# A fused trunk layer: the first group's merge, residual and selection stages run in two passes, tile 0 alone first, and later groups' layer norm is made inside the selection stage ahead

**Profiler page.** The page is one execution under the profiler, slowest core; times in us unless marked ns, Lnnn a source line. Parts: engine busy times, 40 slices in busy tenths (PEclk is TensorE's granted clock), DMA queues, the critical chain, the costliest instruction groups (busy, mean ns, idle before and its releaser), DMA issues.

```text
span 4631.0 us, 46600 instructions
## 1 busy us (share of the span) xinstructions
PE 3422.0 (74%) x16090; PEld 1694.6 (37%) x16090; DVE 2767.4 (60%) x6603; ACT 933.4 (20%) x2008; POOL 2399.4 (52%) x2391
## 2 busy tenths in 40 slices
PE   7988989778979879696999789798763333433455
PEld 4555755445535534253444345443320000000000
DVE  3343411789867744677776767554787667664420
ACT  3552310124522210012444423100110000000000
POOL 0000000134476656555777666555567777777775
PEclk9998999889989889898999999899875555555566
DMA  8774442577799999999999899899999999999998
GB/s 312 272 270 182 170 159 86 210 289 272 262 366 360 360 355 413 380 392 373 384 401 390 324 367 363 347 381 418 350 370 419 419 405 419 420 400 420 420 420 331
DMA packets 445320, 1580.59 MB, mean 341 GB/s; under 512 B 48328, under 2 KB 87624, under 8 KB 434720
## 3 DMA queue, kind: packets, MB, share of 16 engines
q0 software_dynamic: 342688, 1298.29, 71.5%
q1 hardware_dynamic: 100496, 277.67, 16.1%
q10 hardware_dynamic: 1904, 1.65, 0.1%
HBM read 1527.99 MB, written 49.43 MB: 341 GB/s over the span
## 4 chain that ended last, share of the span: by engine, by line
PE 42%; DMA 18%; DVE 17%; POOL 13%; issue 7%; ACT 3%; SPq 0%; ACTq 0%; DVEq 0%; POOLq 0%
DMA peer_v_ring<-in_peer_v,expertsT 11%; PE wide L1832 8%; POOL peer_v_ring L2429 7%; POOL peer_u_ring L2421 6%; PE wide L2133 5%; PE bank L2486 5%; DVE peer_u_ring L2587 4%; DMA peer_u_ring<-in_peer_u,experts 4%; PE wide L753 4%; PE wide L1404 3%; PE wide L1392 2%; PE wide L818 2%; PE bank L1832 2%; PE wide L763 1%; PE wide L799 1%
## 5 line engine op out<-in xcount | busy, mean ns | idle before, releaser
L2421 POOL DMA_INDIRECT peer_u_ring<-in_peer_u,experts x1089 | 1113.6, 1023 | 787.3 <-DVE peer_u_ring L2587 495.8
L2486 PE MATMUL bank<-peer_v_ring,peer_lone 128*32 128x512 f32 x4356 | 803.4, 813 | 820.7 <-DMA peer_v_ring<-in_peer_v,expertsT 741.8
L2429 POOL DMA_INDIRECT peer_v_ring<-in_peer_v,expertsT x1089 | 1105.5, 1015 | 444.0 <-issue 286.6
L2587 DVE SCALAR_TENSOR_TENSOR peer_u_ring<-peer_u_ring,wide 128x1024 f32<-128x1024 f32 x680 | 815.7, 1219 | 430.2 <-DMA peer_u_ring<-in_peer_u,experts 412.9
L2486 PEld LDWEIGHTS bank<-peer_v_ring,peer_lone 128*32 128x32 f32 x4356 | 108.9, 123 | 1367.8 <-issue 1329.2
L2587 DVE SCALAR_TENSOR_TENSOR peer_u_ring<-peer_u_ring,peer_h 128x1024 f32<-128x1024 f32 x409 | 491.3, 1220 | 25.9 <-SPq L274 16.3
L753 PE MATMUL wide<-hT,w_ring 128*128 128x384 f32 x768 | 269.5, 499 | 5.8 <-ACTq L274 3.0
L1404 PE MATMUL wide<-w_ring,hT 128*128 128x256 f32 x1152 | 267.6, 390 | 6.4 <-DVE gla_v L1729 6.4
L2133 PE MATMUL wide<-mT,w_ring 128*128 128x384 f32 x768 | 269.4, 501 | 3.3 <-DMA w_ring<-in_weights 3.3
L2390 POOL MEMSET peer_lone<- 128x1087 f32 x1 | 1.0, 1003 | 495.8 <-SPq L274 495.8
L1404 PEld LDWEIGHTS wide<-w_ring,hT 128*128 128x128 f32 x1152 | 221.0, 195 | 69.7 <-issue 39.3
(11 more groups left out here) (313 smaller groups left out, 4919.9 us busy)
## 6 DMA issues: line engine op xcount, KB each, us to landing
w_ring<-in_weights SPq DMA_DIRECT2D x312, 512.0 KB, 6.6
sb_kc<-in_kcT POOLq DMA_DIRECT2D x16, 2048.0 KB, 7.6
sb_vc<-in_vc POOLq DMA_DIRECT2D x16, 2048.0 KB, 8.7
peer_u_ring<-in_peer_u,experts POOLq DMA_INDIRECT x1089
peer_v_ring<-in_peer_v,expertsT POOLq DMA_INDIRECT x1089
mod_w<-in_w_ada SPq DMA_DIRECT2D x15, 1024.0 KB, 10.9
mod_w_later<-in_w_ada SPq DMA_DIRECT2D x9, 1024.0 KB, 7.9
scores<-sel_sc SPq DMA_DIRECT2D x6, 1024.0 KB, 8.8
```

The lines of the kernel that those rows point to most:

```text
L2421: pool.indirect_dma_start(buffer, None, K.A["peer_u"], bass.IndirectOffsetOnAxis(ap=K.ids_of[:, j % CHOSEN, k:k + 1], axis=0)).then_inc(lo ...
L2429: pool.indirect_dma_start(buffer, None, K.A["peer_v"], bass.IndirectOffsetOnAxis(ap=K.ids_of_turned[:, j % CHOSEN, t:t + 1], axis=0)).then ...
L2486: last = pe.matmul(self.F.psum[strip:strip + 32, :], self.lone[:, mark - at:mark - at + 32], self.buffer("v", m)[0][:, c * HALF:(c + 1) * ...
L2587: dve.scalar_tensor_tensor(u, u, 1.0, h2, ALU.mult, ALU.mult, accum_out=self.dots[:, j % 2, k:k + 1]).then_inc(self.dot_done, 1)
```

**Starting point.**

- time, median of 3 runs: 4625.03 us (4624.44 to 4628.85)
- the profiled execution, its own time: 4633.08 us
- its span in the trace: 4631.0 us
- granted TensorE clock, mean of the span: 0.824 of full speed
- busy: TensorE / VectorE / ScalarE / GpSimd: 3422.0 / 2767.4 / 933.4 / 2399.4 us
- moved by DMA: 1580.59 MB, mean 341 GB/s
- chain that ended last: PE 42%, DMA 18%, DVE 17%, POOL 13%, issue 7%, ACT 3%

**Reference program.**

```python
h  = layer_norm(x) * (1 + scale1) + shift1                # "norm"
# branch B: stick-breaking attention of h                  # "stick"
# branch A: gated linear attention of h                    # "gla"
mix = (sigmoid(gA) * (oA @ w_gla_proj) + sigmoid(gB) * (oB @ w_sb_proj)) @ w_o   # "mix", then "res"
x  = layer_norm(alpha * x + gate1 * mix, ln1_w, ln1_b)
h2 = layer_norm(x) * (1 + scale2) + shift2                # end of "res"
# retrieval (PEER), 8 heads, top 16 of 128 x 128 experts each: 128 experts per token
q  = (h2 @ peer_wq).reshape(n, 8, 2, 128)                 # "select"
s  = einsum('nhpd,hpkd->nhpk', q, peer_keys)
sc, ix = top_k(s, 16)
top, pos = top_k(all sums of sc[..., 0, :] and sc[..., 1, :], 16)
act = gelu(einsum('nhkd,nd->nhk', peer_u[eid], h2))       # gather of rows of peer_u, dots
f   = einsum('nhkd... , nhk', peer_v[eid], softmax(top) * act)   # gather of rows of peer_v, sums
x  = layer_norm(alpha * x + gate2 * f, ln2_w, ln2_b)
```

**Patch.** Norm, stick and gla stay as they are, for three tiles each time. For the first group, mix, res and select are gone through twice: for tile 0 alone, then for tiles 1 and 2. The weights of these three stages (56 chunks of 512 KB) are loaded once more for it. The retrieval's program may start its gathers in tile 0's selection, and its slots begin with the second pass: none in the first pass, slot 114 at the end of the second, then 370 and 754 as before. Tile 1's experts are now picked in the second pass's selection and no longer beside the slots. In tile 0's slots the gathers of `peer_u` go round 11 buffers, where they went round 14, because the sample tile's modulation rows now lie in the other three. For groups 2 and 3 the layer norm's input is loaded, and its VectorE work done in pieces, inside the selection ahead, in buffers of its own. The queries and keys of tile 0's selection lie in places of their own, so that `hT` lives on for the second pass.

```diff
--- before.py
+++ after.py
-NU, NV = 7, 7
+NU, NV, FIRST_RING = 7, 7, 11
...
 def grouped(spans):
-    out, first = [], 0
-    for n, (lo, hi, sample) in enumerate(spans):
-        out.append(Group(n, lo, hi, sample, first, P * first))
-        first += out[-1].nt
-    return out
...
-GROUPS = grouped(((0, 2, True), (2, 5, False), (5, 8, False)))
...
+    fronts, backs, stages, chunks = [], [], 0, 0
+    for (lo, hi, sample), parts in spans:
+        front = Group(len(fronts), lo, hi, sample, sum(g.nt for g in fronts), stages, chunks)
+        stages += FRONT
+        for lo, hi, sample in parts:
+            first = sum(g.nt for g in backs)
+            backs.append(Group(len(backs), lo, hi, sample, first, stages - FRONT, chunks, P * (first - front.first)))
+            stages += len(STAGES) - FRONT
+            chunks += BACK_CHUNKS
+        chunks += MIX_AT
+        fronts.append(front)
+    return fronts, backs, chunks
+GROUPS, BACKS, ALL_CHUNKS = grouped((((0, 2, True), ((0, 1, False), (1, 2, True))), ((2, 5, False), ((2, 5, False),)), ((5, 8, False), ((5, 8, False),))))
+RUNS = [(f, [b for b in BACKS if f.first <= b.first < f.first + f.nt]) for f in GROUPS]
 ORDER = [t for g in GROUPS for t in g.tiles]
+WEIGHTS = [c for _, backs in RUNS for c in (*range(MIX_AT), *(MIX_AT + c for _ in backs for c in range(BACK_CHUNKS)))]
+assert len(WEIGHTS) == ALL_CHUNKS
...
-        upto = min(CHUNKS * G.n + c + self.NW, CHUNKS * len(GROUPS))
+        upto = min(G.chunks + c + self.NW, ALL_CHUNKS)
...
-            sp.dma_start(self.w_ring[:, n % self.NW, :], self.A["weights"][n % CHUNKS]).then_inc(self.w_in[n % self.NW], 16)
+            sp.dma_start(self.w_ring[:, n % self.NW, :], self.A["weights"][WEIGHTS[n]]).then_inc(self.w_in[n % self.NW], 16)
...
-    for g in GROUPS:
-        units += [10.0] * 2
...
+    for g, backs in RUNS:
+        stage("norm", [10.0] * 2)
...
-        units += [2.6] * (2 * 4 * KC)
-        names += ["mix"] * (len(units) - len(names))
-        units += [2.7, 2.7, 2.7, 2.7, 2.0] * g.nt + [3.0] * 5
-        names += ["res"] * (len(units) - len(names))
-        units += [2.5] * (4 * PEER_HEADS) + [2.4] * 4
-        names += ["select"] * (len(units) - len(names))
-        marks.append(len(units))
-    chosen = 4 * PEER_HEADS + 4
-    out = [0] * (marks[0] - chosen) + [2 * max(0, n // 4 - 2) for n in range(chosen)]
...
+        for b in backs:
+            stage("mix", [2.6] * (2 * 4 * KC))
+            stage("res", [2.7, 2.7, 2.7, 2.7, 2.0] * b.nt + [3.0] * 5)
+            stage("select", [2.5] * (4 * PEER_HEADS) + [2.4] * 4)
+            marks.append(len(units))
+    out = [0] * marks[0]
     for n, here in enumerate(marks[:-1]):
         stop = marks[n + 1]
-        before, to = max(out[-1], SLOTS * GROUPS[n].first - MARGIN), SLOTS * GROUPS[n + 1].first - MARGIN
+        before, to = max(0, SLOTS * BACKS[n].first - MARGIN), SLOTS * BACKS[n + 1].first - MARGIN
         total, done = sum(units[here:stop]), 0.0
...
+        room = K.arena(K.stage_at + 4 * max(g.nt for g in GROUPS) * 2 * PEER_HEADS * NKEYS)
+        self.x_later = room.sb("norm_x_later", [P, nt, D])
+        room = K.arena(K.mT_at - 512)
+        self.small_later = room.sb("norm_stats_later", [P, nt, 2, 6]), room.sb("norm_mv_later", [P, nt, 2]), *(room.sb(f"norm_{n}_later", [P, nt]) for n in "vyt")
...
-        if G.n:
-            self.load(sp, G)
...
+    def normalised(self, dve, G):
...
+            dve.tensor_scalar(x[:, i, :], x[:, i, :], mv[:, i, 0:1], y[:, i:i + 1], ALU.subtract, ALU.mult).then_inc(self.ready, 1)
+            yield
...
+        if G.n == 0:
+            for _ in self.normalised(dve, G):
+                pass
...
-            for m, x in enumerate((K.hT, K.hT, self.oA, self.oB)):
+            for m, (x, at) in enumerate(((K.hT, G.at), (K.hT, G.at), (self.oA, 0), (self.oB, 0))):
                 bank = self.bank(G, j, m)
...
-                    last = pe.matmul(out[:, 0:G.T], w[:, k, :], x[:, k, 0:G.T], start=(k == 0), stop=(k == KC - 1))
+                    last = pe.matmul(out[:, 0:G.T], w[:, k, :], x[:, k, at:at + G.T], start=(k == 0), stop=(k == KC - 1))
                 last.then_inc(bank.full, 1)
...
         self.small = room.sb("res_stats", [P, 2, 6]), room.sb("res_mv", [P, 2]), *(room.sb("res_" + n, [P, 1]) for n in "vyt")
         room = K.early()
-        self.mods.append(room.sb("res_mods_s", [P, 3, D]))
-        self.first_mods, self.first_ln1, self.first_x = room.sb("res_first_mods", [P, 3, D]), room.sb("res_first_ln1", [P, 2 * D]), room.sb("res_first_x", [P, 2, D])
+        self.mods.append(Arena(K.nc, room.at + 4 * D * FIRST_RING, room.at + 4 * D * (NU + NV)).sb("res_mods_s", [P, 3, D]))
+        self.first_mods, self.first_ln1, self.first_x = room.sb("res_first_mods", [P, 3, D]), room.sb("res_first_ln1", [P, 2 * D]), room.sb("res_first_x", [P, 1, D])
...
         self.keysT = low.sb("sel_keysT", [P, 2 * PEER_HEADS, NKEYS])
         assert low.at <= K.mT_at
...
-        sp.dma_start(self.keysT[:, :, :], K.A["keysT"]).then_inc(self.const_in, 16)
+        sp.dma_start(self.keysT_of(G)[:, :, :], K.A["keysT"]).then_inc(self.const_in, 16)
...
+            if h == 0 and K.next_front(G):
+                K.norm.load(sp, K.next_front(G))
...
+        if G.nt > 1:
+            sp.wait_ge(self.sc_out, 16 * (self.later(G.first + G.nt - 1) + 1))
...
+        ahead = K.norm.normalised(dve, K.next_front(G)) if K.next_front(G) else iter(())
         for h in range(PEER_HEADS):
             pieces = self.choose(dve, G.first, h, self.sc[:, 0, 2 * h:2 * h + 2, :])
...
+            if h:
+                next(ahead, None)
...
-    IDS_AT = (18,) + (6,) * (TILES - 1)
+    WEIGH_AT, IDS_AT, END_AT, FIRST, SPAN = 2, 6, 9, 10, 116
...
-            users[n % (NU + NV) if n < SLOTS else n % NU].append(("u", n))
+            users[n % FIRST_RING if n < SLOTS else n % NU].append(("u", n))
...
-        pool.wait_ge(K.stage_done, 4 * K.stage(GROUPS[0], "select"))
+        pool.wait_ge(K.stage_done, 4 * K.stage(BACKS[0], "select"))
...
+        runs = []
+        for front, backs in RUNS:
+            runs += [(stage, front) for stage in (norm, stick, gla)] + [(stage, back) for back in backs for stage in (mix, res, select)]
...
-                for G in GROUPS:
-                    for stage in stages:
-                        stage.tensor(pe, G, beside)
+                for stage, G in runs:
+                    stage.tensor(pe, G, beside)
```

More of the change, by code:

```diff
@@ L49 @@
 STAGES = ("norm", "stick", "gla", "mix", "res", "select")
+FRONT = 3
+BACK_CHUNKS = CHUNKS - MIX_AT
 @dataclass
@@ L60 @@
     first: int
-    col0: int
+    stages: int = 0
+    chunks: int = 0
+    at: int = 0
     @property
@@ L240, in stage, with next_front @@
     def stage(self, G, name):
-        return len(STAGES) * G.n + STAGES.index(name)
+        return G.stages + STAGES.index(name)
+    def next_front(self, G):
+        return next((f for f in GROUPS if f.first == G.first + G.nt), None)
     def chunk(self, pe, G, c):
-        n = CHUNKS * G.n + c
+        n = G.chunks + c
         pe.wait_ge(self.w_in[n % self.NW], 16 * (n // self.NW + 1))
@@ L451, in sync, with x_of, small_of @@
         K.start(sp, G, "norm")
-        if G.n:
-            self.load(sp, G)
         K.end(sp)
+    def x_of(self, G):
+        return self.x_later if G.n else self.x
+    def small_of(self, G):
+        return self.small_later if G.n else (self.stats, self.mv, self.v, self.y, self.t)
     def load(self, sp, G):
         for i, t in enumerate(G.tiles):
-            sp.dma_start(self.x[:, i, :], rows(self.K.A["x"])[t]).then_inc(self.x_in[i], 16)
+            sp.dma_start(self.x_of(G)[:, i, :], rows(self.K.A["x"])[t]).then_inc(self.x_in[i], 16)
     def steps_before(self, G):
         return 3 * self.before(G) + RSTD_STEPS * G.n
+    def normalised(self, dve, G):
+        x, (stats, mv, v, y, t) = self.x_of(G), self.small_of(G)
+        n = self.steps_before(G)
+        for i in range(G.nt):
+            dve.wait_ge(self.x_in[i], 16 * sum(i < g.nt for g in GROUPS[:G.n + 1]))
+            for c in range(2):
+                dve.bn_stats(stats[:, i, c, :], x[:, i, c * HALF:(c + 1) * HALF]).then_inc(self.steps, 1)
+            dve.wait_ge(self.steps, n + 2)
+            dve.bn_aggr(mv[:, i, :], stats[:, i, :, :]).then_inc(self.steps, 1)
+            n += 3
+            yield
+        dve.wait_ge(self.steps, n)
+        n = rstd_steps(dve, self.steps, n, mv[:, 0:G.nt, 1], 1.0, LN_EPS, v[:, 0:G.nt], y[:, 0:G.nt], t[:, 0:G.nt])
+        dve.wait_ge(self.steps, n)
+        for i in range(G.nt):
+            dve.tensor_scalar(x[:, i, :], x[:, i, :], mv[:, i, 0:1], y[:, i:i + 1], ALU.subtract, ALU.mult).then_inc(self.ready, 1)
+            yield
     def vector(self, dve, G, beside):
@@ L513, in tensor @@
             for i in range(G.np):
-                last = pe.transpose(out[:, i * P:(i + 1) * P], self.x[:, i, k * P:(k + 1) * P], K.ident[:, :])
```

(73 more changed lines are left out.)

43 lines of the change are left out of this document (15 added, 28 removed).

**Estimate beforehand.** The time was taken as set by how soon the three groups' stages end, with a DMA-full tail of 1,230 us unchanged. Terms +145, 0, -85 and -20 us sum to +40: 4665 us, 8 times in 10 within 4575 to 4725.

**Effect.** Slower: a run takes 0.83% more time than it did.

The changed kernel takes 4666.79 us (median of 10 runs, 4662.27 to 4678.82) against 4628.72 us for the kernel before on the same chips (10 runs, 4623.13 to 4640.64): ratio 1.0083, 95% interval 1.0071 to 1.0094. It is slower by 38 us. The profiled execution took 4670.65 us, its span is 4668.5 us.

What follows compares the result with a forecast made beforehand.

Steps and rivals of the forecast that it cites:

- group 1: Group 1's split into two passes: group 2's stick starts near 1138 us instead of 993, +145 us.
- group 2's first stage: Group 2's stick: gains VectorE time and gets TensorE work, values as many but evener, so 0 us.
- the rest of group 2: The 775 us behind group 2's stick: some 60 slots go, 165 us if DMA alone bound; half taken, -85 us.
- the early layer norm: Layer norm done in the selection ahead: group 3's, off the path, gives -20 us; group 2's is in the 145.
- The split costs TensorE little: Mix in group 1: 1.8 us a chunk for 128 columns against 5.2 for 384, so two passes sum to about the same.
- Tile 0's pass: First pass of group 1: mix 63 us, res 35, select 90 and bound by VectorE; ends about 806 us.
- The second pass: Tiles 1 and 2 in group 1: 114 slots, VectorE busy 271 us, with the starts of three stages about 325 us.
- The way to the other side: Group 2 bound by gathers gives back 160 us, second pass 290 us: -70, 4555 us; faster by over 0.2% had 0.30.

**Why the prediction was right.**

The prediction was 4665 us within 4575 to 4725, slower with 0.61; measured were 4666.79 us, 38 us and 0.83% above the kernel before. The direction and the size are right, and so is the form of the sum: a loss in group 1, most of it given back in group 2, nothing after it. That the sum came out within 2 us is partly luck: its terms were off by 11 us (group 1, forecast too long), 13 us (group 2's first stage, forecast unchanged and shorter by 13), 8 us (the rest of group 2) and 13 us (the early layer norm), and the last two errors cancel most of the first two. One step doesn't add up either: tile 0's pass to 806 us and a second pass of 325 us give 1131 us, where the prediction wrote 1138 and reckoned with 145 us of delay. Measured were 1128 us and 134.

**The main cause.** The split sends group 1 twice through stages with stretches in which TensorE has nothing to do, and this costs about 54 us. With the split and the early layer norms kept, and the retrieval's slots and tile 1's picking put back where they had been, the kernel took 54 us more than the kernel before (ratio 1.0115, interval 1.0084 to 1.0145). In that kernel's trace group 2 starts 70 us late: mix takes 182 us in two passes against 171 in one, res 95 against 73, the selection 170 against 131. Some 50 of these 70 us are idle time of TensorE and some 20 are longer busy time. Group 2 is then 13 us shorter than before the change.

The largest piece is tile 0's selection. It is 84 us long, of which TensorE works 42: VectorE gets the first scores 14 us after its start and then picks for 70 us without a pause, 8.7 us a head. In the kernel before, one picking of that kind ran beside 102 us of TensorE's work for three tiles. The 14 us are paid twice too, and VectorE isn't their cause: each selection starts with the load of its keys, and the first key matmul came 12 to 14 us after the start in the kernel before as in both passes of this one. With three tiles TensorE had 13.5 us of query matmuls to do meanwhile; with one it had 5.7 and waited 6.9. In the second pass of that kernel VectorE is busy only 23 of the selection's 85 us, and there it is mostly TensorE and this load that set the time. That tile 0's selection is bound by VectorE is read from the busy times and waits; neither a run with a shorter picking in tile 0's pass nor one with its keys loaded earlier was made.

**Given back by earlier slots, 25 us.** With 14 slots in the second pass instead of 114 the kernel took 4691.39 us against 4666.79 (ratios 1.0141 and 1.0083). The two intervals (1.0119 to 1.0162 and 1.0071 to 1.0094) are apart. The 100 slots lengthened the second pass by 39 us and shortened group 2 by 56.

**Step by step:**

- *The split costs TensorE little; two passes of mix sum to the same.* Right for mix: 16 matmuls of 128, 256 and 384 columns take 1.79, 3.45 and 5.16 us from start to start, nearly in proportion, and mix is 59 + 113 us of TensorE's time against 167. The prediction looked no further, and over mix, res and selection together TensorE was busy 26 us more (345 against 319), mostly in the selection, where it ran between waits at a lower clock.
- *Tile 0's pass takes 63, 35 and 90 us and ends at 806 us.* 64, 39 and 84 us, and 803.
- *The second pass takes about 325 us, VectorE 271 of them.* 324 us, from 803 to 1128, VectorE 255 of them. Group 2's stick was forecast 145 us late and is 134 us late. The reason given, VectorE, holds for its selection (136 us, VectorE busy 120 and waiting 13 for the first scores): with the second pass's dot products cut to an eighth of their columns the kernel took 4641.99 us, 25 us less, and in its trace this selection is 24 us shorter. It doesn't hold for its mix, where TensorE is busy 113 of 120 us, and which didn't get shorter in that run; and in res it holds only in part: that run shortened it by 4 us, while 14 slots in place of 114 made it 13 us shorter. In res VectorE waited 9 us for rows that were still being gathered, before layer norm work that stands behind them in its program.
- *Group 2's stick gives nothing, as it gains VectorE time and gets TensorE work.* It became 13 us shorter (355 to 342 us). This hides two larger terms: without tile 1's picking in it, and with the old 356 slots in group 2, stick took 325 us; the values that come earlier put 17 us on again (TensorE busy 296 to 321 us).
- *The 775 us behind it give 85, half of what DMA alone would.* Right: gla, mix, res and the selection up to its last key matmul gave 50, 14, 6 and 7, together 77 us (742 to 665). TensorE's busy time there fell by 49 us where 36 had been forecast (its idle time gave the other 28), and DMA moved 296 and 357 GB/s in gla and mix where it had moved 358 and 389. DMA alone would have given 165.
- *The early layer norm of group 3 gives 20 us.* This is the mis-sized term: it gave 7 us (43 to 36 us between group 2's last key matmul and group 3's first stick matmul), and with both early norms taken back the kernel took 4676.82 us, 10 us more, which the intervals don't separate from nothing. In the trace VectorE's last picks end 17 us after the last key matmul; but TensorE's program has matmuls of the retrieval ahead of the next stage's, and it waits 21 of the 36 us for their gathered rows.
- *The way to the other side, a group 2 bound by gathers throughout.* It wasn't: all that left group 2, slots and picking, gave 97 us where 160 would have been needed, and the second pass took 324 us, not 290.

The reloaded weights, 29 MB, look like the cause for a kernel whose DMA is nearly full, and aren't: with three quarters of them left out the kernel took 4656.47 us, 10 us less (and at most some 23, by the intervals), where 53 us would have followed at 415 GB/s. Most of them come while TensorE or VectorE binds. What they cost they cost in one place, at the start of the second selection: 8 of the 10 us are a shorter wait for the first scores, since the keys landed sooner.

The granted clock is lower in these stages too: 0.68 and 0.78 on the mean in tile 0's res and selection, where it was 0.83 and 0.88 for three tiles, so a larger part of them ran at 1.2 GHz and less at 2.4 GHz, in stretches in which TensorE had waited for other engines. The timeline shows it in tile 0's selection, in 16 query matmuls of 128 columns before and after a wait of 4.6 us:

```profile
750.46 1.95 PE L2186 MATMUL wide<-mT,w_ring 128*128 128x128 f32 x16
757.00 0.76 PE L2176 MATMUL wide<-sel_first_keysT,sel_first_qs 128*128 128x128 f32 x2 [4.59 <-ACT sel_first_qs L2205]
757.55 3.32 PE L2186 MATMUL wide<-mT,w_ring 128*128 128x128 f32 x16
```

The Trainium skill, "TensorE: Matmul & The Clock Gate", Part 1, says that an idle TensorE is clocked at half its rate; the trace agrees in kind, and no run here prices it by itself.

**What to carry to other kernels.**

Splitting a group, so that its consumer can start sooner, divides only the work that grows with the number of tiles. Look for the stages in which the engine that does this work idles, and for the load with which a stage starts, and count both anew for each part. Work moved earlier from a stretch where it ran beside other work is paid again where it lands, and only the difference is a gain: here the picking of one tile took 26 us where it came and gave back 28 where it left, and 100 slots took 39 and gave back 56. Bytes that are loaded twice cost little as long as another engine binds the stage in which they come; what they do cost is the delay of a load that somebody waits for.

**What the runs showed of the hardware.**

- Float32 matmuls of 128 columns with a new 128x128 weight each ran at 0.112 us each from start to start, and those of 384 columns at 0.323 us, of which a third is 0.108: next to no fixed cost shows, although the weight loads were busy as long as the matmuls (59.2 of 59.4 us in tile 0's mix).
- VectorE's product with sum took 1.22 us for 1024 columns and 0.28 us for 128, each with 0.08 us of reading the accumulator behind it. These steps overlap: right behind each other two dot products of 1024 columns started 1.14 us apart, not 1.22 or 1.30. The durations for the two widths give 1.05 us per 1000 columns and 0.15 us fixed. The Trainium skill, "VectorE: DVE Perf Modes", section on the TRN2 errata, states a fixed cost of about 150 cycles beside one cycle per element at 0.96 GHz, which is an estimated 0.16 us; this case's trace agrees.
- With the retrieval alone the DMA engines moved up to 420 GB/s in a slice of the page, in both kernels, and 415 GB/s in the mean from 3500 to 4400 us; of the 1612 MB that the kernel after moved, 1560 were read from HBM. The Trainium skill, "DMA: Bandwidth & Descriptors", section "Where 436 GB/s comes from", gives 435 GB/s for the fabric, with which this agrees. It also gives about 358 GB/s as one core's limit for HBM and says that this binds transfers between HBM and SBUF; the trace is 62 GB/s above it, so here it didn't bind.
